# Norm roots moved behind the matmuls, a rearranged expert-routing chain, and constants loaded behind the first weights, in a two-layer MoE trunk

### What does this kernel compute?

```python
def rms_norm(x, g):
    xf = x.astype(jnp.float32)
    y = xf * lax.rsqrt(jnp.mean(xf * xf, axis=-1, keepdims=True) + EPS)
    return (y * g.astype(jnp.float32)).astype(x.dtype)

for i in range(DEPTH):                                # DEPTH = 2
    a = rms_norm(h, attn_norm[i])
    z = a @ w_in[i]                                   # 1024 x 1952
    # q, k, v of 8 latent heads and 4 differential heads, chunk-causal softmax
    ...
    h = h + jnp.concatenate([o_mla, o_diff], axis=-1) @ w_out[i]
    m = rms_norm(h, ffn_norm[i])
    h = h + hierarchical_moe(m, w_group[i], b_group[i], w_router[i], b_router[i],
                             w_gate[i], w_up[i], w_down[i])
    gate = jax.nn.sigmoid(rms_norm(h, ple_norm[i]) @ w_ple_gate[i])
    h = h + gate * (p[i] @ w_ple_proj[i])
```

### Which lines change?

- A tile of `h` is transposed as it is, without its norm root, for the routing logits and for the sigmoid gate; the root multiplies the logits (`scalar=rstd`) and goes into the sigmoid's `scale`. `hn` is no longer made there.
- The high half of the tokens is made tile by tile on ScalarE from `h` (`token_high`); the low half moves from GpSimd (one instruction over 128x2048) to VectorE (two of 128x1024), behind the instruction that releases the prefix matmuls.
- The eight prefix matmuls become two (`Mall`), with two more small VectorE operations ahead of them.
- Dispatch starts on token tile 0 for the first four feature groups; the block table's transposition moves from behind dispatch to before its seventh group, and ScalarE reads the round counts before its last copy.
- The first block's gate and up read `mTs` directly, one feature group after another as these are copied, in place of a copy `xt`.
- At the start, only the identity is loaded ahead of the first weights; the other constants are issued behind them, and the routing weights and feature rows later on ScalarE's queue.

Lists of semaphore counts that only follow from this are left out of the diff.

```diff
 O_BANK = (0, 1)
-DISP_BANK = (6, 7, 0, 1, 2, 3, 4, 6)
+DISP_BANK = (4, 6, 7, 0, 1, 2, 3, 6)
 GU_BANK, H_BANK, Y_BANK = 4, 5, 6
...
                 sp.dma_start(h[:, t, :], x[0, t * P:(t + 1) * P, :]).then_inc(loaded[f"x{t}"], 16)
-            sp.dma_start(cst[:, :], const).then_inc(loaded["const"], 16)
+            sp.dma_start(ident, const[:, C_ID:C_ID + P]).then_inc(loaded["ident"], 16)
...
                     load(layer, kind)
+                    if layer == 0 and kind == "z0":
+                        sp.dma_start(cst[:, C_TRI:NCONST], const[:, C_TRI:NCONST]).then_inc(loaded["const"], 16)
...
-                pool.wait_ge(*s_th.at(l))
-                nc.gpsimd.tensor_tensor(tok_hl[1], hn[:, :, :], tok_hl[0].bitcast(F32), ALU.subtract).then_inc(s_tl.sem, 1)
                 tile_roots(l, 2)
...
-            act.dma_start(per_part[:, :], by_part).then_inc(loaded["gain"], 16)
-            small = ROWS_ROPE + ROWS_DIFF + ROWS_BIAS
-            act.dma_start(per_feat[:, :], by_feat[0:small].partition_broadcast(P)).then_inc(loaded["small"], 16)
-            act.dma_start(vmf[:, 0:ROWS_LAM], by_feat[small:small + ROWS_LAM].partition_broadcast(P)).then_inc(
-                loaded["small"], 16)
+            gains_ = COLS_GAIN + COLS_NORM
+            act.dma_start(per_part[:, 0:gains_], by_part[:, 0:gains_]).then_inc(loaded["gain"], 16)
+            def later_loads():
+                small = ROWS_ROPE + ROWS_DIFF + ROWS_BIAS
+                act.dma_start(per_feat[:, :], by_feat[0:small].partition_broadcast(P)).then_inc(loaded["small"], 16)
+                act.dma_start(vmf[:, 0:ROWS_LAM], by_feat[small:small + ROWS_LAM].partition_broadcast(P)).then_inc(
+                    loaded["small"], 16)
+                act.dma_start(per_part[:, gains_:], by_part[:, gains_:]).then_inc(loaded["small"], 16)
...
+            def token_high(l, t):
+                act.wait_ge(*s_rs.at(l, TT + t + 1))
+                act.activation(tok_hl[0][:, t, :], h[:, t, :], ACT.Copy, scale=rstd[:, t:t + 1]).then_inc(s_th.sem, 1)
...
             norm_tile(0, 0)
+            later_loads()
             act.wait_ge(loaded["gain"], 16)
...
                 square(l, 1, 1)
-                norm_tile(l, 1)
                 square(l, 1, 2)
                 evac(l, 2, 0)
+                token_high(l, 0)
                 square(l, 1, 3)
                 evac(l, 2, 1)
-                act.wait_ge(*s_hn1.at(l, 2))
-                act.activation(tok_hl[0], hn[:, :, :], ACT.Copy).then_inc(s_th.sem, 1)
+                token_high(l, 1)
                 act.wait_ge(*s_ra.at(l, 1))
...
                 for k in range(1, KD, 2):
+                    if k == KD - 1:
+                        act.wait_ge(*s_ctl.at(l))
+                        rounds_, before = round_counts(act)
                     act.wait_ge(*s_disp.at(l, k + 1))
...
                                    scale=g_in[:, l, 2, k:k + 1]).then_inc(s_da.sem, 1)
-                act.wait_ge(*s_ctl.at(l))
                 act.wait_ge(*s_dv.at(l))
...
                 act.wait_ge(*s_pad.at(l))
-                rounds_, before = round_counts(act)
...
-                copy_x(0, 0)
                 copy_x(1, 1)
...
                 square(l, 2, 2)
-                norm_tile(l, 2)
                 square(l, 2, 3)
...
                     act.wait_ge(*s_gt.at(l, j + 1))
-                    act.activation(sig[:, j, :], PS[:, j, :], ACT.Sigmoid).then_inc(s_sg.sem, 1)
+                    act.wait_ge(*s_rs.at(l, 2 * TT + j // 2 + 1))
+                    act.activation(sig[:, j, :], PS[:, j, :], ACT.Sigmoid,
+                                   scale=rstd[:, j // 2:j // 2 + 1]).then_inc(s_sg.sem, 1)
...
                 add_out(3)
+                evac(l, 2, 1)
                 mean(l, 1, 1)
-                norm_tile(l, 1)
-                evac(l, 2, 1)
...
-                dve.wait_ge(*s_rl.at(l))
-                link(tt(R["lg"], PS[:, 4, 0:TT * (NG + NE)].rearrange("p (t n) -> p t n", t=TT),
-                        bias[:, l, :].unsqueeze(1).broadcast_to([P, TT, NG + NE]), ALU.add))
+                for t in range(TT):
+                    dve.wait_ge(*s_rl.at(l, t + 1))
+                    dve.wait_ge(*s_rs.at(l, TT + t + 1))
+                    ins = stt(out=rt["lg"][:, t, :], in0=PS[:, 4 + t, 0:NG + NE],
+                              scalar=rstd[:, t:t + 1], in1=bias[:, l, :], op0=ALU.mult, op1=ALU.add)
+                link(ins)
                 lgg, lge = rt["lg"][:, :, 0:NG], rt["lg"][:, :, NG:NG + NE]
...
                 link(tt(R["Mpre"], R["t1"], R["t2"], ALU.add))
-                tt(Mp[:, :], rt["Mpre"][:, 0, :], rt["Mpre"][:, 1, :], ALU.add)
-                tt(R["M"], R["oh1"], R["oh2"], ALU.add).then_inc(s_M.sem, 1)
+                tt(Mall[:, 0::2, :], rt["Mpre"][:, 0:1, :].broadcast_to([P, 2, NE]),
+                   rt["Mpre"][:, 1:2, :].broadcast_to([P, 2, NE]), ALU.add)
+                link(tt(R["M"], R["oh1"], R["oh2"], ALU.add))
+                tt(Mall[:, 1, :], Mall[:, 0, :], rt["M"][:, 0, :], ALU.add)
+                tt(Mall[:, 3, :], rt["M"][:, 0, :], rt["M"][:, 1, :], ALU.add).then_inc(s_M.sem, 1)
+                for t in range(TT):
+                    dve.wait_ge(*s_th.at(l, t + 1))
+                    stt(out=tok_hl[1][:, t, :], in0=h[:, t, :], scalar=rstd[:, t:t + 1],
+                        in1=tok_hl[0][:, t, :].bitcast(F32), op0=ALU.mult, op1=ALU.subtract).then_inc(s_tl.sem, 1)
...
                     link(ts(pdis[:, t, :], iota_slot, slot_of[:, 0, t:t + 1], None, ALU.is_equal))
-                    ins = stt(out=pdis[:, t, :], in0=iota_slot, scalar=slot_of[:, 1, t:t + 1], in1=pdis[:, t, :].bitcast(F32),
-                              op0=ALU.is_equal, op1=ALU.add)
-                ins.then_inc(s_P.sem, 1)
+                    stt(out=pdis[:, t, :], in0=iota_slot, scalar=slot_of[:, 1, t:t + 1], in1=pdis[:, t, :].bitcast(F32),
+                        op0=ALU.is_equal, op1=ALU.add).then_inc(s_P.sem, 1)
...
                 for k in range(0, KD, 2):
+                    if k == 6:
+                        dve.wait_ge(*s_blkT.at(l))
+                        cp(ctl[:, :], PS[0:2, 5, 4 * NE:4 * NE + P]).then_inc(s_ctl.sem, 1)
                     dve.wait_ge(*s_disp.at(l, k + 1))
...
                        ALU.mult).then_inc(s_dv.sem, 1)
-                dve.wait_ge(*s_blkT.at(l))
-                cp(ctl[:, :], PS[0:2, 5, 4 * NE:4 * NE + P]).then_inc(s_ctl.sem, 1)
...
                 add_tokens(1)
-                mean(l, 2, 0)
                 add_tokens(2)
                 add_tokens(3)
-                mean(l, 2, 1)
-                norm_tile(l, 2)
+                mean(l, 2, 0)
                 evac(l, 3, 0)
                 evac(l, 3, 1)
+                mean(l, 2, 1)
...
                     pe.wait_ge(*s_oc.at(l))
+                elif n_ == 0:
+                    pe.wait_ge(*(s_hn1 if t else s_hn0).at(l))
                 else:
-                    pe.wait_ge(*(s_hn1 if t else s_hn0).at(l, (1, None, 2, 3)[n_]))
+                    pe.wait_ge(*s_h.at(l, 4 * (n_ - 2) + 2 * t + 2))
                 for k in range(KD):
...
-            pe.wait_ge(loaded["const"], 16)
+            pe.wait_ge(loaded["ident"], 16)
             for l in range(DEPTH):
...
                 pe.wait_ge(*s_hTs.at(l, 3))
+                pe.wait_ge(loaded["const"], 16)
                 scores(0)
...
                     for k in range(KD):
-                        ins = mm(PS[:, 4, t * (NG + NE):(t + 1) * (NG + NE)], aT[:, k, t * P:(t + 1) * P], w_rt[:, l, k, :],
+                        ins = mm(PS[:, 4 + t, 0:NG + NE], aT[:, k, t * P:(t + 1) * P], w_rt[:, l, k, :],
                                  start=(k == 0), stop=(k == KD - 1))
-                    return ins
+                    ins.then_inc(s_rl.sem, 1)
                 aT_ready(l, 1, 0)
...
                 aT_ready(l, 1, 1)
                 out_part(1, 0)
-                turn_tile(l, 2, hn, 0)
+                turn_tile(l, 2, h, 0)
                 out_part(1, 1)
                 used()
...
                 aT_ready(l, 2, 0)
                 route(0)
-                turn_tile(l, 2, hn, 1)
+                turn_tile(l, 2, h, 1)
                 aT_ready(l, 2, 1)
-                ins = route(1)
-                ins.then_inc(s_rl.sem, 1)
+                route(1)
                 pe.wait_ge(*s_M.at(l))
-                M0, M1 = rt["M"][:, 0, :], rt["M"][:, 1, :]
-                mm(PS[:, 5, 0:NE], ones, Mp[:, :], start=True, stop=False)
-                mm(PS[:, 5, 0:NE], tri, M0, start=False, stop=True)
-                mm(PS[:, 5, NE:2 * NE], ones, Mp[:, :], start=True, stop=False)
-                mm(PS[:, 5, NE:2 * NE], ones, M0, start=False, stop=False)
-                mm(PS[:, 5, NE:2 * NE], tri, M1, start=False, stop=True)
-                mm(PS[:, 5, 2 * NE:3 * NE], ones, Mp[:, :], start=True, stop=True)
-                mm(PS[:, 5, 3 * NE:4 * NE], ones, M0, start=True, stop=False)
```

(71 more changed lines are left out.)

### What does the profiler show before the change?

The page is one execution under the profiler, slowest core; times in us unless marked ns, Lnnn a source line. Parts: engine busy times, 40 slices in busy tenths (PEclk is TensorE's granted clock), DMA queues, the critical chain, the costliest instruction groups (busy, mean ns, idle before and its releaser), DMA issues.

```text
span 928.9 us, 13541 instructions
## 1 busy us (share of the span) xinstructions
PE 836.8 (90%) x4710; PEld 472.7 (51%) x4710; DVE 321.3 (35%) x851; ACT 263.4 (28%) x610; POOL 66.0 (7%) x67
## 2 busy tenths in 40 slices
PE   3999989489999999998999899885899999999898
PEld 2445854365555555443444368554555555554443
DVE  0554841552222222223123458217322222222232
ACT  2212631223222232223220246131322223222231
POOL 0333000100000000000032210011000000000000
PEclk9999989589999999998999989895999999999999
DMA  9550000949999999999035200039599999999911
GB/s 341 190 181 1 1 1 21 419 163 406 417 418 418 419 418 418 418 416 387 4 129 200 91 1 1 1 132 417 206 418 417 418 418 417 418 418 418 407 73 46
DMA packets 55634, 243.86 MB, mean 263 GB/s; under 512 B 3888, under 2 KB 6448, under 8 KB 38960
## 3 DMA queue, kind: packets, MB, share of 16 engines
q1 hardware_dynamic: 54896, 242.40, 65.2%
q10 hardware_dynamic: 704, 1.03, 0.3%
HBM read 242.36 MB, written 1.05 MB: 262 GB/s over the span
## 4 chain that ended last, share of the span: by engine, by line
PE 73%; DVE 7%; SPq 7%; DMA 7%; issue 3%; ACT 2%; ACTq 0%; POOL 0%; DVEq 0%; POOLq 0%
PE PS L1711 19%; PE PS L1482 12%; PE PS L1743 10%; PE PS L1647 6%; PE PS L1799 6%; PE PS L1755 6%; PE PS L1456 5%; DMA ring<-in_w_up 5%; SPq L572 4%; PE PS L1693 2%; PE PS L1792 2%; DMA ring<-in_w_in 2%; SPq L576 1%; PE PS L1490 1%; SPq L516 1%
## 5 line engine op out<-in xcount | busy, mean ns | idle before, releaser
L1711 PE MATMUL PS<-ring,aT 128*64 128x256 f32 x2048 | 234.5, 382 | 12.9 <-ACT aT L892 6.8
L1711 PEld LDWEIGHTS PS<-ring,aT 128*64 128x64 f32 x2048 | 147.5, 138 | 116.9 <-issue 46.3
L1743 PE MATMUL PS<-ring,ocat 128*64 128x512 f32 x512 | 126.3, 615 | 0.0
L1482 PE MATMUL PS<-ring,aT 128*128 128x512 f32 (+1 forms) x256 | 109.0, 582 | 11.3 <-issue 4.5
L1381 DVE TENSOR_TENSOR ocat<-ocat,PS 128x128 f32<-128x128 f32 x64 | 18.4, 288 | 208.9 <-ACT ocat L907 205.9
L1755 PE MATMUL PS<-pdt,tok 64*128 64x512 f32 x512 | 77.4, 421 | 7.8 <-DVE tok L1393 7.8
L1482 PEld LDWEIGHTS PS<-ring,aT 128*128 128x128 f32 x256 | 48.3, 193 | 69.2 <-issue 62.1
L897 ACT ACTIVATE pdt<-PS,aT 128x512 fp32r<-128x512 f32 x64 | 44.0, 688 | 117.0 <-PE PS L1743 117.0
L903 ACT ACTIVATE ocat<-PS 128x256 f32<-128x256 f32 x64 | 24.6, 384 | 184.1 <-PE PS L1711 184.1
L1755 PEld LDWEIGHTS PS<-pdt,tok 64*128 64x128 f32 x512 | 43.9, 186 | 38.4 <-issue 23.1
L1390 DVE SCALAR_TENSOR_TENSOR pdt<-PS,aT,pdt 128x512 fp32r<-128x512 f32 x64 | 48.1, 751 | 29.0 <-ACT pdt L897 29.0
(11 more groups left out here) (259 smaller groups left out, 799.0 us busy)
## 6 DMA issues: line engine op xcount, KB each, us to landing
ring<-in_w_gate SPq DMA_DIRECT2D x64, 1024.0 KB, 15.7
ring<-in_w_up SPq DMA_DIRECT2D x64, 1024.0 KB, 17.7
ring<-in_w_down SPq DMA_DIRECT2D x64, 1024.0 KB, 18.1
ring<-in_w_in SPq DMA_DIRECT2D x6, 2048.0 KB, 14.2
ring<-in_w_out SPq DMA_DIRECT2D x4, 2048.0 KB, 8.8
ring<-in_w_ple_gate SPq DMA_DIRECT2D x4, 2048.0 KB, 22.7
ring<-in_w_in SPq DMA_DIRECT2D x2, 1664.0 KB, 17.0
ring<-in_w_ple_proj SPq DMA_DIRECT2D x2, 1024.0 KB, 15.4
```

What stands on the lines that cost most here:

```text
L1482: ins = mm(PS[:, b, 0:n], aT[:, k, t * P:(t + 1) * P], w[:, k, :], start=(k == 0), stop=(k == KD - 1))
L1711: ins = mm(PS[half * BLK:(half + 1) * BLK, GU_BANK, 0:FF], xt[:, r % 2, k, :], w[half][:, k, :], start=(k == 0), stop=(k == KD - 1))
L1743: ins = mm(PS[half * BLK:(half + 1) * BLK, Y_BANK, :], hT[:, r % 2, k, :], w[:, k, half * CB:(half + 1) * CB], start=(k == 0), stop=(k == ...
```

### What were the times without the change?

| | |
|---|---|
| time, median of 3 runs | 931.78 us (931.66 to 932.12) |
| profiled execution, time | 930.68 us |
| profiled execution, span | 928.9 us |
| TensorE matmul busy | 836.8 us (90%) |
| VectorE, ScalarE busy | 321.3 us (35%), 263.4 us (28%) |
| GpSimd busy | 66.0 us (7%) |
| DMA | 243.86 MB, mean 263 GB/s |
| mean granted TensorE clock | 0.953 |

### What happened to the run time?

New time over old: 0.9738, so faster.

| | before | changed |
|---|---|---|
| median | 931.95 us (931.66 to 933.26) | 907.49 us (904.97 to 911.21) |
| ratio | | 0.9738, 95% interval 0.9701 to 0.9775 |
| profiled execution: time, span | 930.68, 928.9 us | 911.21, 909.4 us |
| its mean granted TensorE clock | 0.953 | 0.961 |

The account below looks back on a forecast made before the run. Serial chains, not throughput, were taken to bound the kernel where the change acts. First block 7 us earlier in layer 0, 5.7 in layer 1, plus 3.5 at the start, sum to 16.2 us: 915.5 us, range 911.5 to 920.

Parts of the forecast that it names:

- a full weight stream stands still and is started again by the first block: Expert loop: weight stream, full at 416 GB/s, falls to 2 GB/s while routing finishes, restarts when first block's gate and up end.
- The start: Start of the kernel: weights arrive before most constants, so the first projection starts near 12.9 us, 3.5 us earlier.
- Routing matmuls to dispatch: Routing: GpSimd subtraction gone 2.0 us, fewer prefix matmuls about 2, dispatch on tile 0 1.2, new VectorE operations cost about 2.
- Transposing without the root: Routing: transposing tile 1 without waiting for its norm gives 1.3 us.
- Dispatch to the end of the first block: Layer 0: dispatch from near 180.6 still takes 10.15 us, reading round counts about 2; block ends near 197.4, 7 us earlier.
- One for one to the end: Expert loop: every microsecond by which the first block ends earlier reaches the end, as long as the stream stays full.
- The layer's end: End of each layer: TensorE is busy with the small projection while the norm is made; gain nothing, at most 0.3 us.
- the root's term: Routing: the 1.3 us from transposing tile 1 without waiting for its norm.
- the gap and block behind dispatch: After dispatch: first block follows without the copy, TensorE still reads round counts, about 2 us; block ends near 197.4 us.

### Why the prediction of 915.5 us was too cautious

**The main cause.** What made the kernel faster is that the stream of expert weights stands still for a shorter time while routing finishes. Before, the 12.6 MB of the first four experts had arrived near 192 us, and the stream then stood still until the first block's gate and up matmuls ended at 204.4. (The loads of further experts, behind these four, are called new here.) From the second new load to the loop's end it takes 208.2 us before, 208.1 and 208.3 after, so nothing in the loop makes up for a late start. The change ends the first block 11.7 us (layer 0) and 9.1 us (layer 1) sooner after the output projection. From that projection to the loop's end it took 258.99 and 255.95 us before, 248.36 and 248.66 after: 10.6 and 7.3 us of the gain. Holding back only the weight queue until the first block's down matmuls, with TensorE's instructions untouched, put 7.6 us back in each layer: the kernel took 925.34 us, where a second measurement of the changed kernel gave 911.54. That a full weight stream stands still and is started again by the first block, the prediction had right as a mechanism. Stretches of the kernel before (us, length, busy of PE, PEld, DVE, ACT, POOL, clock, DMA share, GB/s):

```profile
191.00:192.00 1.00, 1.00 (x6) 1.00 (x6) 0.42 (x1) 0.60 (x1) 0.00 (x0) 1.00 1.00 374
192.00:193.00 1.00, 1.00 (x6) 1.00 (x6) 0.62 (x1) 0.09 (x1) 0.00 (x0) 1.00 0.34 116
193.00:194.00 1.00, 1.00 (x6) 1.00 (x6) 0.13 (x1) 0.63 (x1) 0.00 (x0) 1.00 0.04 14
```

and of the changed one:

```profile
190.00:191.00 1.00, 1.00 (x13) 0.78 (x10) 0.90 (x5) 0.00 (x0) 0.00 (x0) 1.00 0.90 320
191.00:192.00 1.00, 0.41 (x4) 0.00 (x0) 1.00 (x3) 0.38 (x1) 0.00 (x0) 1.00 0.15 53
192.00:193.00 1.00, 0.50 (x4) 0.50 (x5) 0.41 (x2) 0.64 (x1) 0.00 (x0) 1.00 0.24 33
193.00:194.00 1.00, 1.00 (x12) 1.00 (x11) 0.00 (x0) 0.00 (x0) 0.00 (x0) 1.00 0.66 246
...
198.00:199.00 1.00, 0.52 (x6) 0.19 (x2) 0.00 (x0) 0.38 (x1) 0.00 (x0) 1.00 0.30 115
```

In layer 0 a pause of 12 us from the last weights to the next issue (192.3 to 204.7) became one of about 1 (190.8 to 191.7); until data flow again it is some 14 and 2.5 us. A second, shorter hole is left at 198 to 200 us (115 and 66 GB/s), between the first and the second new load.

**The start: right.** It forecast 3.5 us, from a first projection whose tokens were ready before its weights. The projection started 3.4 us earlier (12.98 against 16.39), and with only the order of the loads at the start put back it started 3.0 us later again. What that is worth at the end is less sharp: that kernel's median was 3.0 us above the second measurement of the changed kernel, but 1.8 when each is counted against the kernel before on its own chip, and its profiled execution was no slower, as it met less half clock in later stages.

**Routing matmuls to dispatch: right.** It forecast 2.0 from GpSimd's subtraction, 2 from fewer prefix matmuls and 1.2 from dispatching tile 0 first, less 2 for new VectorE work: 3.2. The stretch went from 14.97 to 11.7 us in both layers, 3.3 less. Of the parts only the first was tested alone; the prefix matmuls took 1.11 us in place of 3.62, which is 2.5 less, and the low half on VectorE took 2.48 us. The cause named for the slow step, that it stood beside GpSimd's subtraction, is shown: before, both ended at the same moment (168.28 + 4.50 and 170.65 + 2.16 give 172.8), and with the subtraction alone moved to VectorE the step took 0.17 us. The Trainium skill, page "SBUF — State Buffer", section "SBUF: two separate sides", says that VectorE and GpSimd share one pair of ports, and that between a VectorE operation with two inputs in SBUF, as this one has, and a GpSimd operation that reads SBUF, whichever starts first holds the pair for its whole instruction; the common end at 172.8 agrees.

**Transposing without the root: the wait right, its worth too small.** It forecast 1.3 us from no longer waiting for the norm before the second tile is transposed. The transposition started 1.5 and 1.4 us sooner after the projection (2.15 and 2.19 us, before 3.63 and 3.63). But the stretch to the routing matmuls' end fell by 2.9 and 3.1. The rest is TensorE's clock: these matmuls took 3.60 us in both layers before and 3.00 and 1.95 now, and in layer 0 transposition and copy took 2.44 instead of 3.30. With the root alone put back ahead of the transposition they took 3.60 us again in both layers, and the loops ended 2.6 and 2.7 us later. The prediction counted the wait and let the clock stand. The line after, of layer 1:

```profile
611.81 1.95 PE L1675 MATMUL PS<-per_part,aT 128*128 128x36 f32 x16 [1.32 <-ACT aT L764]
```

How the clock falls on these 16 matmuls differs from one execution to the next: in all six stretches that still had the wait, of three kernels, they took 3.60 us; in all twelve without it, of six profiles, between 1.95 and 3.02. The granted clock (the third number from the end of a line) over routing and over dispatch with first block, before, layer 0 and layer 1:

```profile
159.66:185.12 25.46, 11.13 (x56) 10.40 (x56) 13.64 (x44) 5.56 (x11) 5.58 (x3) 0.56 0.97 390
185.12:204.50 19.38, 15.71 (x66) 12.06 (x67) 12.17 (x49) 4.06 (x7) 0.00 (x0) 0.79 0.38 152
...
617.92:642.59 24.67, 10.32 (x57) 9.80 (x57) 13.64 (x44) 5.56 (x11) 5.59 (x3) 0.61 0.96 391
642.59:659.70 17.11, 13.94 (x66) 11.21 (x66) 12.16 (x49) 4.01 (x6) 0.00 (x0) 0.86 0.47 189
```

and after:

```profile
158.34:177.62 19.28, 7.02 (x45) 6.56 (x45) 12.36 (x46) 4.91 (x11) 1.09 (x2) 0.64 0.95 383
177.62:191.45 13.83, 13.28 (x65) 11.28 (x65) 12.17 (x49) 3.39 (x6) 0.00 (x0) 0.89 0.98 396
...
607.20:625.45 18.25, 5.96 (x45) 5.53 (x45) 12.34 (x46) 4.91 (x11) 1.08 (x2) 0.69 0.92 378
625.45:641.40 15.95, 14.35 (x65) 11.39 (x65) 13.29 (x51) 4.41 (x7) 0.00 (x0) 0.82 0.96 379
```

The clock has two levels, 2.4 GHz (1.0) and 1.2 GHz (0.5), so a mean of 0.56 over 25.46 us is 22.4 us at the lower one (0.44 x 2 x 25.46). Summed over both stretches the lower level held for 30.5 us in layer 0 and 24.0 in layer 1 before, and for 16.9 and 17.1 after; worked out in the same way it was some 17 us in both layers of a second profile of the changed kernel, and 20.4 and 20.3 with the root alone put back. TensorE, idle for more than half of the routing, falls to the half clock there and carries it into dispatch and first block; a shorter routing chain shortens that too. The Trainium skill, page "TensorE: Matmul & The Clock Gate", section "What's actually happening", calls the half rate the default that activity releases; these rows agree.

**Dispatch to the end of the first block: too small.** It forecast that dispatch still takes 10.15 us and that a gap of about 2 us follows for TensorE's reading of the round counts; its sum leaves 4.65 us for the first block in layer 0. Dispatch took 9.61 us in layer 0 and 10.75 in layer 1 (granted clock over dispatch and first block: 0.89 and 0.82). The gap was 0.52 and -0.07 us (negative: the two overlap), and the block took 3.67, at full clock. The reading of the counts exists, and takes 1.6 to 1.8 us from the moment the block table is written to the first block's start, wherever the table comes. With the table left behind dispatch it stood open as a gap of 2.2 and 2.0 us; in the changed kernel the table is written 1.25 and 1.75 us before dispatch ends, and the reading runs beside it. So the step that failed is the overlap: the prediction added the reading behind dispatch. The gap gave 1.5 to 2 us more than forecast in each layer, and the full clock 1.0 us in layer 0. But little of this gap reached the end, as follows.

**One for one to the end: from the wrong event.** The prediction passed on every microsecond of the first block's end. But here the loop's end follows the second new load, which is issued when the second block's gate and up matmuls end: it came 208.1 to 208.4 us behind that load in both layers of the kernel before, of that kernel with only the low half moved, of the changed kernel in both profiles, and of the changed kernel with the old start, with the first block's tokens copied again and with the root put back (209.4 and 208.2 with the block table written behind dispatch). Between 196 and 204 us of the changed kernel the stream moved 327 GB/s, against 417 later in the loop: it isn't full until the loads behind the second block run. Where the first new load comes so late that this hole closes, it sets the end instead: with the weight queue held back the two loads were issued 2 us apart, and the loop ended 213.0 and 213.1 us behind the first, but 211.1 behind the second. In these traces the loop ends at the later of the first load plus 213 us and the second plus 208 (one stretch, with the table late, a microsecond after that). The second load came 10.5 and 7.4 us sooner, and so did the loop's end (10.6 and 7.3); 1.2 and 1.8 us of the first block's gain went into TensorE's new wait for VectorE's placement work ahead of the second block (1.09 us in layer 0). So with ScalarE's copy of the first block's tokens put back, which ends that block 1.8 us later in layer 0, the second load was 0.6 us later, the loop's end 0.6, and the kernel took 912.02 us, 0.5 over the second measurement of the changed kernel. Reading the tokens directly brings hardly anything here.

**The layer's end: right.** No gain beyond 0.3 us was forecast, as TensorE is busy with the small projection while the root is made. From the loop's end to layer 1 it took 53.54 before and 53.40 after. The 1.5 us less at the end of layer 1 did not return in the second profile of the changed kernel (50.50 before, 48.97, then 50.55).

**In sum:** per layer the first block came 11.7 and 9.1 us sooner, where 7 and 5.7 were forecast. What failed is above all the size of the root's term and of the gap and block behind dispatch: in layer 0 1.6 us more came from the root, 1.5 from the gap, 1.0 from the block and 0.5 from a shorter dispatch; in layer 1 1.8 from the root and 2.1 from the gap, less 0.6 for a longer dispatch. The step from the first block to the loop's end erred the other way and by luck took back part of it: 17.9 us arrived at the loops' ends, where 12.7 were forecast and 20.8 would have arrived one for one. With 3.4 from the start that is 21.3 us. Attention took 2.1 and 1.3 us longer in the profiled execution, at a granted clock of 0.96 and 0.94 against 0.98 and 0.95, with the same instructions; the kernel before with only the low half moved also took 145.3 us in layer 0, and variants of the changed kernel took 143.4 to 147.1 in layer 1. So that looks like scatter and no cost of the change. It is also part of why the gain measured 24.5 us once (907.49) and 19.3 the second time (911.54): the size of the gain is known to some 3 us only, and where in the fastest executions, of 905 us, the rest was saved stays open, since none of them was profiled.

### What carries over to other kernels?

Look for the moment at which a saturated weight stream stands still, and at the one event that starts it again: everything ahead of that event is on the critical path, and then look for the second such event. Here a chain of another engine ended next, so that 1.8 us on the first block were worth 0.6. Where TensorE waits in short pieces, count with a wait also the matmuls behind it at the half clock: here 1.5 us of wait were worth 2.9 and 3.1 us. And where an engine has to read a value before it goes on, have the value written while its earlier work still runs: here that hid 1.6 to 1.8 us.

### What was not expected of the hardware?

- In the changed kernel single executions spread over 6 us (904.97 to 911.21, and 908.62 to 913.97 in a second measurement), in step with the mean granted clock (0.970 to 0.961), with the same instructions. An effect below 3 us could be read only from the stages of the profiles, not from medians of four.
- A stretch of waits that began 1.5 us sooner let the routing matmuls of layer 1 run in 1.95 us instead of 3.60, and in layer 0 in 3.00; in the second profile it was 3.02 and 2.50. The same instructions met the clock differently in two layers of the same program and in two executions.
- The reading of the round counts kept its length, 1.6 to 1.8 us from the table's writing to the first block, but ran beside matmuls that TensorE still had in hand, so that it cost 0.5 us or nothing.
